# First attention of a two-layer trunk: probabilities normalised before the value product, heads handled in pairs, values as the stationary operand

## The diff under test

- The pair n, n + 1 of heads goes through together. A quarter's first pair has its scores after unit 0, its 18 transposes after unit 2 and its value products in the middle of unit 4; the second pair has scores in the middle of unit 5, transposes in the middle of unit 7 and value products after unit 8.
- The 18 transposes write six banks (in the last quarter two, one group at a time); six tiles, five of them in `hn`, hold the copies.
- The probabilities are divided by their sum before they are transposed: VectorE scales the first query half, ScalarE the second.
- In the value product the values (64 columns) are stationary and the transposed probabilities move, 256 and 128 columns; the two heads of a pair write the two halves of the partitions of bank 7. This gives y already transposed, so `transpose_pair` goes; ScalarE and VectorE split y into its two parts from bank 7.
- In the last quarter the output projection is cut into 16 parts of one slice of K each, which stand between the pieces of the two last pairs.
- At the end of the second attention one wait is split in two, the last VectorE split of a slab stands behind the heads, and the last part of the output projection is cut in two.

```diff
         def transposed_bank(n, g):
 
-            return bank[2 if g == 1 and n % QH != 1 else 5]
+
+            if n < 3 * QH:
+                return bank[2 + 2 * g + n % 2]
+            return bank[(5, 3)[n % 2]]
+
+        def weights_tile(n, g):
+
+            at_ = (n % 2) * G + g
+            return hn.rearrange("p t d -> p (t d)")[:, at_ * SEEN:(at_ + 1) * SEEN] if at_ < 5 else a_pT[:, :]
+
+        def y_tile(p, high):
+
+            kept, late = (d_hi, x_hi) if high else (d_lo, x_lo)
+            return kept[:, p] if p <= SK else late[:, p]
...
+            def keep_y_hi(p):
+                act.wait_ge(s_pv, (p + 1) * G)
+                nc.scalar.activation(y_tile(p, True), bank[7][:, 0:T], ACT.Copy).then_inc(s_yhi, 1)
...
             def probabilities(n):
                 act.wait_ge(s_max, n + 1)
-                if n >= 2:
-                    act.wait_ge(s_y, n - 1)
                 for qt, cols in enumerate((slice(0, P), slice(P, SEEN))):
                     ins = nc.scalar.activation(a_s[:, n % 2, :, cols], a_s[:, n % 2, :, cols], ACT.Exp,
                                                bias=nmax[:, n % 2, qt:qt + 1], accum_out=zsum[:, n % 2, qt:qt + 1])
                 ins.then_inc(s_exp, 1)
+                act.wait_ge(s_exp, n + 1)
+                act.wait_ge(s_zinv, n + 1)
+                late = a_s[:, n % 2, :, P:SEEN]
+                nc.scalar.activation(late, late, ACT.Copy, scale=zinv[:, n % 2, 1:2]).then_inc(s_late, 1)
+
+            def keep_transposed(n, g):
+
+                act.wait_ge(s_pv, (n // 2) * G)
+                for m in (n, n + 1):
+                    act.wait_ge(s_pT, pair_count(m, g))
+                    nc.scalar.activation(weights_tile(m, g), transposed_bank(m, g)[:, 0:SEEN],
+                                         ACT.Copy).then_inc(s_pTread, 1)
+
...
+            for q in range(QUARTERS):
+                n = (q - 1) * QH
                 for u in range(DIL_UNITS):
+                    if q >= 2 and u == 0:
+                        keep_y_hi(n // 2 - 1)
+                    if q >= 1 and u == 3:
+                        for g in range(G):
+                            keep_transposed(n, g)
+                    if q >= 1 and u == 5:
+                        keep_y_hi(n // 2)
+                    if q >= 1 and u == 6:
+                        probabilities(n + 2)
+                    ahead()
+                    if q >= 1 and u == 1:
                         probabilities(n)
+                        probabilities(n + 1)
+                    if q >= 1 and u == 6:
+                        probabilities(n + 3)
+                    if q >= 1 and u == 7:
+                        for g in range(G):
+                            keep_transposed(n + 2, g)
+                    g, part = divmod(u, 3)
+                    if q >= 2 and u == 2:
+                        act.wait_ge(s_pv, (q - 1) * QH // 2 * G)
+                    if part == 2:
+                        keep_v(a_v[:, q % 2, g], 1)
+            n = (QUARTERS - 1) * QH
+            keep_y_hi(n // 2 - 1)
             ahead()
+            probabilities(n)
+            probabilities(n + 1)
+            ahead()
+            for g in range(G):
+                keep_transposed(n, g)
+            keep_y_hi(n // 2)
+            ahead()
+            probabilities(n + 2)
+            probabilities(n + 3)
+            for g in range(G):
+                keep_transposed(n + 2, g)
+            keep_y_hi(n // 2 + 1)
             ahead()
...
+            def keep_y_lo(p):
+                dve.wait_ge(s_yhi, p + 1)
+                nc.vector.tensor_tensor(y_tile(p, False), bank[7][:, 0:T], y_tile(p, True).bitcast(F32),
+                                        ALU.subtract).then_inc(s_ylo, 1)
...
+                last = dict(read_order(n))
+                for i, g in read_order(n):
                     m = n + i
-                    dve.wait_ge(s_scores, score_count(m, g))
+                    dve.wait_ge(s_scores, pair_count(m, g))
                     if m >= 2:
-                        dve.wait_ge(s_pT, (m - 2) * G + g + 1)
+                        dve.wait_ge(s_pT, pair_count(m - 2, g))
                     nc.vector.scalar_tensor_tensor(out=a_s[:, m % 2, g], in0=dist[:, g], scalar=negslope[:, m:m + 1],
                                                    in1=score_bank(m, g)[:, 0:SEEN], op0=ALU.mult,
                                                    op1=ALU.add).then_inc(s_scread, 1)
...
+            def scale_early(n):
+                dve.wait_ge(s_exp, n + 1)
+                nc.vector.reciprocal(zinv[:, n % 2], zsum[:, n % 2]).then_inc(s_zinv, 1)
                 dve.wait_ge(s_zinv, n + 1)
-                nc.vector.tensor_tensor(hn[:, :, n * DH:(n + 1) * DH],
+                early = a_s[:, n % 2, :, 0:P]
+                nc.vector.tensor_scalar(early, early, zinv[:, n % 2, 0:1], None, ALU.mult).then_inc(s_early, 1)
...
+            for q in range(QUARTERS):
+                n = (q - 1) * QH
                 for u in range(DIL_UNITS):
+                    if q >= 2 and u == 0:
+                        keep_y_lo(n // 2 - 1)
+                    if q >= 1 and u == 1:
                         bias_scores(n)
+                    if q >= 1 and u == 5:
+                        keep_y_lo(n // 2)
+                    if q >= 1 and u == 6:
+                        scale_early(n + 2)
+                    ahead()
+                    if q == 0 and u == 0:
+                        keep_rstd_row(0)
+                    if q == 0 and u == 4:
+                        distances()
+                    if q == 1 and u == 0:
+                        dve.wait_ge(s_dmask, 2)
+                    if q >= 1 and u == 1:
+                        scale_early(n)
+                        scale_early(n + 1)
+                    if q >= 1 and u == 5:
+                        bias_scores(n + 2)
+                    if q >= 1 and u == 6:
+                        scale_early(n + 3)
+                    features(q, u)
+            n = (QUARTERS - 1) * QH
+            keep_y_lo(n // 2 - 1)
+            bias_scores(n)
+            scale_early(n)
+            scale_early(n + 1)
             ahead()
+            ahead()
+            keep_y_lo(n // 2)
+            bias_scores(n + 2)
+            scale_early(n + 2)
+            scale_early(n + 3)
+            ahead()
+            keep_y_lo(n // 2 + 1)
...
 
             for q in range(QUARTERS):
                 for u in range(SB_UNITS):
-                    ahead()
+                    final = q * SB_UNITS + u == QUARTERS * SB_UNITS - 1
+                    if not final:
+                        ahead()
                     if q == 0 and u == 0:
                         keep_rstd_row(2)
                     middle, end = HEADS_IN.get(q * SB_UNITS + u, ([], []))
                     for n in middle:
                         head_slot(n)
+                    if final:
+                        ahead()
                     if u < 2:
                         keep_features((b_qT, b_kT)[u][:, 2 * q:2 * q + 2], (DH ** -0.5, 1.0)[u])
                     else:
...
             def scores(n, g):
 
-                if n % QH == 0:
-                    pe.wait_ge(s_pTread, n * G)
-                if n % QH == 0 and g == 2:
-                    pe.wait_ge(s_y, n)
-                if n % QH == 2:
-                    pe.wait_ge(s_scread, read_count(n + 1, 0) if g == 2 else G * n)
+                if n >= 2 and score_bank(n + 1, g) is bank[7]:
+                    pe.wait_ge(s_ylo, n // 2)
+                if n == LAST_PAIR and g == 2:
+                    pe.wait_ge(s_scread, read_count(n + 1, 0))
                 for m in (n, n + 1):
                     matmul(score_bank(m, g)[:, 0:P], qk_part(a_qT, m, g, slice(0, P)),
...
                            qk_part(a_kT, m, g, slice(0, T)), start=True, stop=True).then_inc(s_scores, 1)
 
             def transpose_p(n, g):
-                m = n * G + g
-                if g == 0:
-                    pe.wait_ge(s_exp, n + 1)
-                if m >= 2:
-                    pe.wait_ge(s_pTread, m - (1 if g and transposed_bank(n, g) is not transposed_bank(n, g - 1) else 0))
-                for a in range(3):
-                    ins = nc.tensor.transpose(transposed_bank(n, g)[:, a * P:(a + 1) * P],
-                                              a_s[:, n % 2, g, a * P:(a + 1) * P], ident[:, :])
-                ins.then_inc(s_pT, 1)
+
+                for m in (n, n + 1):
+                    if g == 0:
+                        pe.wait_ge(s_early, m + 1)
+                        pe.wait_ge(s_late, m + 1)
+                    if g and n >= 3 * QH:
+                        pe.wait_ge(s_pTread, pair_count(m, g - 1))
+                    for a in range(3):
+                        ins = nc.tensor.transpose(transposed_bank(m, g)[:, a * P:(a + 1) * P],
+                                                  a_s[:, m % 2, g, a * P:(a + 1) * P], ident[:, :])
```

(234 more changed lines are left out.)

5 lines of the change are left out of this document (removed).

## What the kernel has to compute

```python
def dilated_window_branch(q, k, v, window, dilation, slopes):      # three (window, dilation) groups
    ...
    scores = jnp.where(valid[None, None, :, None], scores + bias, -jnp.inf)
    s_max = jnp.max(scores, axis=-1, keepdims=True)
    p = jnp.exp(scores - s_max)
    z = jnp.sum(p, axis=-1)
    out = jnp.einsum('brnqhk,brnkhd->brnqhd', p, vband)
    out = out / z_q[..., None]
    lse = s_max[..., 0].transpose(0, 1, 2, 4, 3) + jnp.log(z_q)
    ...
def dilated_mixer(hn, w_in, w_out, slopes):
    ...
    wts = jax.nn.softmax(jnp.stack(lses, axis=0), axis=0)
    y = jnp.sum(wts[..., None] * jnp.stack(outs, axis=0), axis=0)
    return y.reshape(b, s, D_ATTN).astype(hn.dtype) @ w_out
```

## The kernel as it stood

| | |
|---|---|
| time, median of 3 runs | 1704.71 us (1704.69 to 1705.75) |
| the profiled execution | 1706.2 us, span 1704.4 us |
| TensorE matmul busy | 1670.3 us, 98% of the span |
| VectorE, ScalarE busy | 1282.2 us (75%), 1058.7 us (62%) |
| chain of work that ended last | TensorE 93%, ScalarE 2%, VectorE 2% |
| granted TensorE clock | 1.00 in every stretch of the first attention |
| 285 to 300 us and 300 to 315 us (last quarter's heads) | TensorE busy 12.70 and 13.31 of 15 us |
| TensorE idle up to 420 us, waiting for `a_pT` | 4.4 us in 12 waits for value products, 0.8 us in 1 for a transpose |

### One profiled run, no edit

How to read it: one execution, slowest core, us unless ns; L and a number is a source line. 1 busy time by engine, 2 the same in 40 slices (tenths; PEclk the granted TensorE clock), 3 DMA queues, 4 the chain that set the end, 5 groups by cost and what they waited for, 6 DMA issues and landing times.

```text
span 1704.4 us, 25191 instructions
## 1 busy us (share of the span) xinstructions
PE 1670.3 (98%) x9677; PEld 1451.2 (85%) x9677; DVE 1282.2 (75%) x1103; ACT 1058.7 (62%) x983; POOL 66.1 (4%) x94
## 2 busy tenths in 40 slices
PE   8999999999999999999999999999999999999997
PEld 8999998899998987788888888888888888888885
DVE  5655464655444655698998998988988988988988
ACT  4444444544443555577777777777777777777775
POOL 0100000011110111000000000000000000000000
PEclk9999999999999999999999999999999999999998
DMA  9444432365556533399999999999999999999992
GB/s 345 155 143 139 134 125 99 104 209 183 176 195 196 176 123 110 109 350 393 364 360 373 358 369 363 366 374 355 368 373 353 374 374 353 367 378 356 365 380 99
DMA packets 256302, 463.91 MB, mean 272 GB/s; under 512 B 7232, under 2 KB 56416, under 8 KB 256240
## 3 DMA queue, kind: packets, MB, share of 16 engines
q1 hardware_dynamic: 254624, 457.22, 75.3%
q0 software_dynamic: 1616, 5.80, 0.9%
HBM read 460.90 MB, written 2.10 MB: 272 GB/s over the span
## 4 chain that ended last, share of the span: by engine, by line
PE 93%; ACT 2%; DVE 2%; issue 2%; DMA 0%; POOL 0%; DVEq 0%; SPq 0%; ACTq 0%; POOLq 0%
PE bank L1337 90%; PE bank L1789 1%; ACT w_hi L547 1%; PE bank L1529 1%; PE bank L1773 0%; ACT a_pT L632 0%; DVE w_lo L854 0%; DMA h<-in_x 0%; PE bank L1458 0%; DVE x_lo L916 0%; DVE b_sp L1111 0%; POOL b_sp L496 0%; DVE b_z L1115 0%; DVE b_z L1120 0%; ACT hn L554 0%
## 5 line engine op out<-in xcount | busy, mean ns | idle before, releaser
L854 DVE TENSOR_TENSOR w_lo<-raw,w_hi 128x2048 fp32r<-128x2048 f32 x435 | 994.1, 2291 | 285.6 <-ACT w_hi L547 282.2
L547 ACT ACTIVATE w_hi<-raw 128x2048 fp32r<-128x2048 f32 x435 | 832.5, 1918 | 377.1 <-PE bank L1337 377.1
L1337 PE MATMUL bank<-w_hi,g_hi 128*128 128x512 f32 x896 | 355.3, 397 | 1.6 <-DVE g_lo L1218 1.5
L1337 PE MATMUL bank<-w_lo,g_hi 128*128 128x512 f32 x896 | 349.5, 390 | 0.0
L1337 PE MATMUL bank<-w_hi,g_lo 128*128 128x512 f32 x896 | 348.8, 389 | 0.0
L1337 PE MATMUL bank<-x_hi,w_hi 128*128 128x256 f32 x960 | 274.4, 286 | 0.0
L1337 PE MATMUL bank<-x_hi,w_lo 128*128 128x256 f32 x960 | 271.8, 283 | 0.0
L1337 PE MATMUL bank<-x_lo,w_hi 128*128 128x256 f32 x960 | 271.7, 283 | 0.0
L1337 PEld LDWEIGHTS bank<-w_lo,g_hi 128*128 128x128 f32 x896 | 168.1, 188 | 36.1
L1337 PEld LDWEIGHTS bank<-w_hi,g_hi 128*128 128x128 f32 x896 | 168.3, 188 | 35.0 <-issue 1.6
L1337 PEld LDWEIGHTS bank<-w_hi,g_lo 128*128 128x128 f32 x896 | 168.5, 188 | 33.2
(11 more groups left out here) (202 smaller groups left out, 1568.9 us busy)
## 6 DMA issues: line engine op xcount, KB each, us to landing
raw<-in_moe_w_gate_up SPq DMA_DIRECT2D x224, 1024.0 KB, 6.8
raw<-in_moe_w_down SPq DMA_DIRECT2D x112, 1024.0 KB, 5.1
raw<-in_dil_w_in SPq DMA_DIRECT2D x36, 1024.0 KB, 4.8
raw<-in_ffn_w_gate_up SPq DMA_DIRECT2D x28, 1024.0 KB, 5.0
raw<-in_ffn_w_down SPq DMA_DIRECT2D x14, 1024.0 KB, 4.8
raw<-in_sb_w_qkv SPq DMA_DIRECT2D x12, 1024.0 KB, 4.9
raw<-in_dil_w_out SPq DMA_DIRECT2D x4, 1024.0 KB, 4.8
raw<-in_sb_w_out SPq DMA_DIRECT2D x4, 1024.0 KB, 4.9
```

The source lines that it names most:

```text
L547: nc.scalar.activation(w_hi[:, b], raw[:, a], ACT.Copy).then_inc(s_hi, c[s_hi].step())
L854: nc.vector.tensor_tensor(w_lo[:, b], raw[:, a], w_hi[:, b].bitcast(F32), ALU.subtract).then_inc(s_split, c[s_split].step())
L1337: return nc.tensor.matmul(*a, **k)
```

## On the chip

| | before | after |
|---|---|---|
| time, median | 1705.23 us (1704.69 to 1705.97, 4 runs) | 1692.01 us (1690.75 to 1692.70, 4 runs) |
| span of the profiled execution | 1704.4 us | 1690.9 us |

What follows compares the result with a forecast made beforehand. TensorE was taken to bound the kernel, 98% busy at full clock. The terms -12 - 1 + 3 + 3 - 1 gave -8 us, about 1697 us; looser transpose bounds made it 1696 us, range 1686 to 1704.

Steps and rivals of the forecast that it cites:

- a pair of heads saves 2 us: Three quarters with units: an old pair costs 6.6 us, a new one 4.5 to 4.9 us; six pairs give 12 us.
- the turning over of y: Inside the quarters: the 8 transposes of y there go, about 1 us more saved.
- half a us of waiting a pair in the quarters: Between scores and transposes, with slab splits between: 0.5 us of waiting a pair, 3 us lost in all.
- The chain of bias, maxima, exponentials and scaling: Two heads' work from scores to transposes: about as long as the two units there, about 11.7 us.
- the last quarter loses 3 us: Last quarter: about 6 us waiting for each of two pairs, against 4 us idle before, 4 less work, 1 for y.
- the end of the second attention loses its wait of 1 us: End of the second attention: its 1 us wait goes, saving 1 us.
- the forecast's own sum of 8 us: Whole kernel: -12 - 1 + 3 + 3 - 1 = -8 us, about 1697 us; looser transpose bounds make 1696 likelier.
- Four of five terms: The sum's five: pairs -12, transposes of y -1, quarters' waits +3, last quarter +3, end of second attention -1 us.

## Review

### Why the prediction was right in sign and size of the whole, and where its terms were off

The forecast was 1696 us, 9 us faster; measured were 1692.0 us, 13.2 us faster. The main cause of the gain is that the first attention takes less TensorE time in the three quarters where TensorE hardly waits for it: 18.65 us less, of which the new form of the value product (values stationary, transposed probabilities moving, two heads at once) is 10.4 us. With the old form alone put back, the three quarters took 200.2 instead of 189.8 us and the kernel lost its gain (1703.8 to 1708.5 us, median 1707.5, against 1704.8 before).

**Forecast: a pair of heads saves 2 us. It saved 2.9.** The 2 us came from 6.6 us for an old pair and 4.5 to 4.9 us for a new one, and made 12 us for six pairs. Of the measured 18.65 us, 0.8 us are the turning over of y, for which 1 us had been forecast, and 0.4 us idle time ahead of the last quarter's first scores; 17.5 us are left, 2.9 us a pair. Of that the form of the product is 1.74 us: 18 products in 3.94 us became 12 in 2.10 us. Waits for copies that are gone make 0.6 us (0.25, 0.65 and 0.25 us in each quarter, 3.45 us over six pairs). The last 0.6 us lie, by the traces, in the transposes and the scores. The same 108 transposes took 14.3 us before, from start to start and without their waits, in 27 pieces, and 12.0 us after in six; the same scores took 14.2 us in twelve pieces and then 13.0 us in six. That fewer separate pieces is the reason is argued from this; no run isolates it. The term that was mis-sized is mostly the new pair: its pieces take 4.1 us. The forecast had counted a transpose by the duration of six (0.82 us), which has the pipeline's tail in it: start to start 18 took 1.88 us, not 2.5. Nor had it counted anything for the scores.

**Why the form pays.** The number of columns is no explanation: a pair moved 18 times 64, 1152 columns, and now moves 6 times 384, 2304 columns. Two things are to be seen in the starts. In the old form an instruction with 64 moving columns took 0.109 us, about as much as a transpose with 128 (1.88 us for 18, 0.104 us each) and as an instruction with 128 moving columns in the new form (164.58 to 164.69 us, 0.11 us); so it paid for length that it did not use. In the new form 256 columns take 0.21 us, and the two heads' instructions start 0.01 us apart. By these starts twelve new products one after the other would take about 3.8 us (an estimate: six times two instructions of 0.21 and two of 0.11 us), hardly less than the old 3.94. So, by this estimate, the exchange alone would gain almost nothing; it pays because with 64 columns on the stationary side two heads go through side by side. No run exchanges the operands without the two halves. The Trainium skill, "TensorE: Matmul & The Clock Gate", section "LDWEIGHTS (loading the stationary operand)", puts a weight load at its columns divided by 1.2, by estimate 107 ns for 128 columns. The trace's 0.109 us agrees; that the load is what bounds the old form is argued from this, not shown by a run. For the exchange of operands with two halves the Trainium skill has a rule as well, "TensorEngine Tiling (Array Packing)", section "When to Use Tiling": where the moving side has 64 columns or fewer, exchange it with the stationary side and take two column tiles. The trace agrees: 18 products in 3.94 us became 12 in 2.10 us.

**Forecast: half a us of waiting a pair in the quarters. Almost none came.** The chain of bias, maxima, exponentials and scaling was sized rightly and just fits. Of the second pair of the first such quarter, the scores start at 105.59 us, and the transposes start at 119.38 us with the first head's, while ScalarE's last scaling, for the other head, starts at 118.81 us and takes 0.94 us:

```profile
105.59 2.24 PE L1382 MATMUL bank<-a_kT,a_qT 64*128 64x128 f32 x24
119.38 2.35 PE L1566 MATMUL bank<-ident,a_s 128*128 128x128 f32 x18
...
118.81 0.94 ACT L644 ACTIVATE a_s<-a_s,zinv 128x768 f32<-128x768 f32 x1 [0.98 <-DVE zinv L1040]
```

The end of the chain still costs 0.2 us there, too short for the list of waits: the fourth transpose, the other head's first, starts 0.29 us behind the third, where others stand 0.11 us apart, and the 18 take 2.10 us instead of 1.88. It is so in the second pair of each of the three quarters, and is counted in the 2.9 us a pair.

**Forecast: the last quarter loses 3 us. It lost 9.1 us.** The waits were sized well, 12 us forecast and 11.7 us found, against 4 us before. Three things were off. The waits cost a second time: TensorE went on at half clock behind them, and with idle matmuls in the waits, which shortened none of them, the quarter ended 2.9 us sooner. The change also brought a wait of 0.8 us for the next stage's input. And the work saved there is 2.3 us, by subtraction (7.7 + 0.8 + 2.9 - 9.1), not 5. More than half of that last miss is the cutting of the output projection, for which the forecast had no term: with the idle matmuls, and so at full clock, the value products take 3.9 us less than before (4.8 against 8.7 us) and the turning over of y 0.8 us less, but the projection's 96 products take 24.4 us in 13 pieces against 22.9 us in seven. Of the waits, 4.2 us are the scaling that now stands ahead of the transposes, since without it they fell from 11.7 to 7.5 us; the rest ends with an exponential. The Trainium skill, "TensorE: Matmul & The Clock Gate", section "What's actually happening", says that the array stands at the lower clock by default and activity releases it; the trace agrees, with 0.50 to 0.56 granted behind the idle time and 1.00 where idle matmuls filled it.

**Forecast: the end of the second attention loses its wait of 1 us. It lost another.** The wait for the last part of y did go, but 0.8 us came back at once as a wait for the next stage's input. The 4.0 us gained come mostly from another place: a wait of 2.2 us for the values, which VectorE's split of a slab had held up, and 1.6 us of lowered clock behind it (from the scores behind the wait to the projection's sixth product 4.6 us before, 663.07 to 667.67 us, and 3.0 us after, 651.33 to 654.31 us). With the changed lines there put back the kernel took 1695.1 us, and the second attention with its projection 126.95 instead of 122.69 us. After the change these scores start at 651.33 us, ahead of ScalarE's making of the values at 651.97 us, so they no longer wait for them at all; what the new order on VectorE adds to that is open.

Against the forecast's own sum of 8 us, the pairs gave 5.5 us more, the quarters' waits 3 us, the idle time ahead of the last quarter 0.4 us and the second attention 3 us more; the last quarter took 6.1 us, the turning over of y 0.2 us and the start 0.1 us: 13.5 us, the difference of the spans. Four of five terms were off by 3 us or more, and that the total came within 5 us is partly luck, as their errors partly cancelled.

### What to carry to other kernels

Price a short matmul from start to start, with a run of them in a row, and ask whether its moving side is long enough to pay for its stationary side; with 64 columns, exchanging the operands and putting two heads into the two column halves nearly halved the piece (3.94 to 2.10 us), and gave the result in the layout that the next product wants. A chain that just fits between two units costs next to nothing, and the same chain at the end of a stage costs all that the little work there does not cover (11.7 us here): keep separate sums for the two places. Count each wait of some microseconds on TensorE with what the lower clock takes behind it (here 2.9 us behind 11.7, and 1.6 behind 2.2).

### What was not expected of the hardware

- A wait of 2.2 us, with TensorE busy before it, was followed by a granted clock of 0.65 over the next 3 us at the end of the second attention (0.50 with the old lines there put back in the changed kernel), and the slow stretch cost 1.6 us on top of the wait.
- Idle matmuls that shorten no wait made the last quarter 2.9 us shorter.
